# A 32-byte offset of the activations moved in front of the weights' halves

### What is the reference?

```python
# first block
h = rmsnorm(x, norm1_w[l])
proj = h @ w_in[l]              # pool, q, k, v, z, a, bt, xr, gr
...
x = x + mixed @ w_out[l]
x = x + conv_ffn(rmsnorm(x, norm2_w[l]), ffn_up[l], ffn_conv_w[l], ffn_down[l])
# two hybrid layers
h = _rmsnorm(x, g_pre)
u = h @ w_in                    # latents, b_q .. c_z, gate_logits
...
y = gates[:, :, 0] * (branches[0] @ w_branch[0])
for n in range(1, N_BRANCH):
    y = y + gates[:, :, n] * (branches[n] @ w_branch[n])
return y @ w_out
```

### What does the change do?

The eight-column tensor `h_offset`, 32 bytes in each partition and never read or written, is removed, and one of the same size, `w_offset`, is allocated before `w_hi`. Tensors lie one behind another in the order of allocation. So `w_hi`, `w_lo` and `x` begin 32 bytes later than before, and 32 bytes past a multiple of 64; `raw` stays on a multiple of 64; `h`, `mixed` and all behind them stay where they are, `h` and `mixed` 32 bytes past a multiple of 64 as before. No instruction is added, taken away or reordered.

```diff
         raw = sb("raw", [4, UNIT])
+        w_offset = sb("w_offset", 8)
         w_hi = sb("w_hi", [2, UNIT], F32R)
         w_lo = sb("w_lo", [2, UNIT], F32R)
         x = sb("x", [KT, SEQ])
-        h_offset = sb("h_offset", 8)
         h = sb("h", [KT, 2 * SEQ], F32R)
         mixed = sb("mixed", [KT, 2 * SEQ], F32R)
```

### What does the profiler show before the change?

The page is one execution under the profiler, slowest core; times in us unless marked ns, Lnnn a source line. Parts: engine busy times, 40 slices in busy tenths (PEclk is TensorE's granted clock), DMA queues, the critical chain, the costliest instruction groups (busy, mean ns, idle before and its releaser), DMA issues. The chain is left out here.

```text
span 3369.3 us, 73004 instructions
## 1 busy us (share of the span) xinstructions
PE 3324.0 (99%) x27834; PEld 3280.7 (97%) x27834; DVE 2177.4 (65%) x3568; ACT 1706.8 (51%) x2788; POOL 300.0 (9%) x314
## 2 busy tenths in 40 slices
PE   8999999999999999999999999999999999999999
PEld 7999999999999999899999999999899999999999
DVE  7667666656656666677656665665767765666665
ACT  5555644434434455655544554444655554554443
POOL 1010100000000025011002200001001100210000
PEclk9999999999999999999999999999999999999999
DMA  5234455555555554344455545554444445445554
GB/s 191 105 112 147 176 184 188 188 186 187 189 185 187 187 187 163 135 163 160 159 199 184 183 161 190 188 198 175 146 152 162 154 172 208 177 163 188 187 206 162
DMA packets 90622, 584.18 MB, mean 173 GB/s; under 512 B 10480, under 2 KB 11120, under 8 KB 28400
## 3 DMA queue, kind: packets, MB, share of 16 engines
q1 hardware_dynamic: 88992, 577.47, 47.8%
q0 software_dynamic: 1488, 4.72, 0.4%
HBM read 580.05 MB, written 2.10 MB: 173 GB/s over the span
## 5 line engine op out<-in xcount | busy, mean ns | idle before, releaser
L172 DVE TENSOR_TENSOR w_lo<-raw,w_hi 128x768 fp32r<-128x768 f32 (+5 forms) x1202 | 1371.2, 1152 | 418.7 <-ACT w_hi L161 411.7
L191 PE MATMUL bank<-h,w_hi 128*128 128x256 f32 x5216 | 1475.7, 283 | 19.0 <-DVE w_lo L172 12.5
L192 PE MATMUL bank<-h,w_hi 128*128 128x256 f32 x5216 | 1458.3, 280 | 0.0
L193 PE MATMUL bank<-h,w_lo 128*128 128x256 f32 x5216 | 1458.1, 280 | 0.0
L161 ACT ACTIVATE w_hi<-raw 128x768 fp32r<-128x768 f32 (+4 forms) x1190 | 1095.2, 968 | 617.7 <-PE bank L193 544.6
L191 PEld LDWEIGHTS bank<-h,w_hi 128*128 128x128 f32 x5216 | 983.1, 188 | 26.1 <-DVE w_lo L172 10.9
L192 PEld LDWEIGHTS bank<-h,w_hi 128*128 128x128 f32 x5216 | 983.3, 189 | 2.9 <-issue 1.9
L193 PEld LDWEIGHTS bank<-h,w_lo 128*128 128x128 f32 x5216 | 983.0, 188 | 0.0
L191 PE MATMUL bank<-mixed,w_hi 128*128 128x256 f32 x2272 | 634.5, 279 | 0.7 <-DVE w_lo L172 0.7
L192 PE MATMUL bank<-mixed,w_hi 128*128 128x256 f32 x2272 | 633.9, 279 | 0.0
L193 PE MATMUL bank<-mixed,w_lo 128*128 128x256 f32 x2272 | 633.9, 279 | 0.0
(11 more groups left out here) (405 smaller groups left out, 3279.1 us busy)
## 6 DMA issues: line engine op xcount, KB each, us to landing
raw<-in_w SPq DMA_DIRECT2D x485, 1024.0 KB, 4.8
raw<-in_w_br SPq DMA_DIRECT2D x96, 512.0 KB, 3.9
raw<-in_w_uq SPq DMA_DIRECT2D x8, 768.0 KB, 4.4
raw<-in_w_ukv SPq DMA_DIRECT2D x8, 512.0 KB, 3.4
bias_t<-in_bias POOLq DMA_DIRECT2D x16, 192.0 KB, 4.2
x<-in_x SPq DMA_DIRECT2D x4, 512.0 KB, 8.4
raw<-in_w_kr SPq DMA_DIRECT2D x4, 512.0 KB, 3.2
out_x<-x SPq DMA_DIRECT2D x3, 512.0 KB, 7.4
```

The source lines that it names most:

```text
L172: dve.tensor_tensor(w_lo[:, b % 2, c], raw[:, b, c], w_hi[:, b % 2, c].bitcast(F32), ALU.subtract).then_inc(S["lo_done"], 1)
L191: pe.matmul(o, w_hi[:, b % 2, c], a_hi, start=start and k == t0, stop=False)
L192: pe.matmul(o, w_hi[:, b % 2, c], a_lo, start=False, stop=False)
L193: last = pe.matmul(o, w_lo[:, b % 2, c], a_hi, start=False, stop=stop and k == t0 + nt - 1)
```

### What were the times without the change?

| | |
|---|---|
| time, median of 3 runs | 3374.11 us (3372.32 to 3380.14) |
| profiled execution | 3371.0 us, its span 3369.3 us |
| TensorE matmul busy | 3324.0 us, 99% of the span, 27834 instructions |
| TensorE weight load busy | 3280.7 us, 97% |
| VectorE / ScalarE busy | 2177.4 us (65%) / 1706.8 us (51%) |
| granted TensorE clock, mean | 0.998 of full |
| all DMA | 173 GB/s over the span |

### What did the forecast say?

The prediction took TensorE to bound the kernel, matmuls busy for 99% of the span. Its one term, 23904 x 1.5 ns or 36 us, added to 3374 us gave 3410 us, range 3371 to 3448 us.

### Faster or slower?

The edit cost 2.0% of the run time.

The kernel became slower: 3444.63 us (3444.41 to 3445.62, 4 runs) against 3377.12 us (3372.32 to 3384.64, 4 runs) of the kernel before, a ratio of 1.0199 with a 95% interval of 1.0184 to 1.0215, or 67.5 us. The time lies near the upper end of the stated range of 3371 to 3448 us. The loss is 1.9 times the 36 us of the prediction's sum, and 2.1 times the 32.9 us from 3377.12 to the 3410 us that it gave. Against the median of 13 later executions of the kernel before, 3373.8 us, it is 70.9 us.

The account below looks back on a forecast made before the run.

Parts of the forecast that it names:

- the prediction's sum: All stationary weight tiles of the main stream: 23904 matmuls x 1.5 ns is 36 us, all on the path setting the end.
- TensorE bounds the kernel: Whole kernel: matmuls busy for 99% of the span, so only the distance between two matmul starts can move the time.
- a stationary tile off a multiple of 64 costs 1.3 to 1.6 ns: Matmuls of 256 moving columns: claimed cost per stationary tile off a multiple of 64, whatever the moving operand's place.
- The price of 1.5 ns: Main stream: cost per matmul, taken from the 1.3 to 1.6 ns read from narrow projection and head_values against 116.7 ns.
- the right sign: Whole kernel: slower by over 0.2%, chance 0.70; within 0.2% had 0.22, faster by over 0.2% 0.08.
- the two slow samples: Narrow projection at 117.7 ns per start and head_values at 118.3 ns, against 116.7 ns with weights stationary on multiples of 64.
- head_values was to stay as it is: head_values, 1536 matmuls: it keeps its stationary h, always 32 past, so its pace of 118.3 ns should not change.
- stationary tiles at 32 cost nothing: Main stream, rival: slow streams have other causes, head_values loses 1.6 ns per matmul; about 3372 us, no separate chance given.
- two operands with the same remainder of 64 cost about 4 ns: Main stream, rival: 12 of 48 narrow-projection loads share remainders, 4 ns each, nearly 100 us here; no separate chance given.

### Why was the prediction wrong in size and in its reason?

- **What bounds the kernel.** The prediction said that TensorE bounds the kernel, so that nothing but the time from one matmul's start to the next could move the total. That held: with the same instructions TensorE's busy time rose by 77.4 us and the span by 73.6 us, while the time without a matmul went from 45.3 to 41.5 us, at a mean granted clock of 0.998 in both.
- **The main cause.** Call "distance" the place in a partition where the moving operand begins less that of the stationary one, modulo 128 bytes. The kernel became slower because the change made it 0 instead of 32 for the weights (stationary) and the activations (moving). At distance 0 a matmul of 256 columns started every 120.0 ns instead of every 116.7 ns; 23904 of them x 3.3 ns is 79 us. TensorE's busy time rose by 77.4 us, and the medians by 67.5 us (four executions of each kernel; 70.9 us against 13 later ones of the kernel before). It is the distance and not the place of either operand, as the table shows. With the weights left at 32 and the activations moved on by another 32 bytes, the kernel took 3374.7 us, as before the change; with both on a multiple of 128, and so again at distance 0, it took 3445.7 us. Both paces are also those of one unbroken stretch of 6910 starts in the two profiles: 806.17 us before, 829.19 us after.

| weights, activations (place modulo 128) | distance | short stretches of the main stream | stretch of 6910 starts | median time |
|---|---|---|---|---|
| 0, 32 (before) | 32 | 116.7 ns | 806.17 us, 116.7 ns | 3373.8 us (13 executions) |
| 32, 64 | 32 | 116.7 and 117.8 ns | 813.85 us, 117.8 ns (an execution of 3381.8 us) | 3374.7 us |
| 64, 96 | 32 | 116.9 ns | 806.17 us, 116.7 ns | 3379.9 us |
| 32, 32 (after) | 0 | 120.0 ns | 829.19 us, 120.0 ns | 3444.6 us |
| 0, 0 | 0 | 120.0 ns | 829.19 us, 120.0 ns | 3445.7 us |
| 64, 32 | 96 | 120.0 ns | 829.19 us, 120.0 ns | 3442.2 us |
| 0, 64 | 64 | 117.7 and 113.3 ns | 813.85 us, 117.8 ns | 3390.2 us |
| `w_hi` 0, `w_lo` 32, activations 96 | 96, 96, 64 | 117.9 ns | 813.84 us, 117.8 ns | 3395.3 us |

- **The step that failed.** The prediction held that a stationary tile off a multiple of 64 costs 1.3 to 1.6 ns, whatever the place of the moving operand, and its only term was 23904 x 1.5 ns = 36 us. Rule and size both failed: with every stationary weight tile 32 bytes past a multiple of 64 the kernel took 3374.7 us, no loss at all, and with every one on a multiple of 64 (place 64, activations at 32) it took 3442.2 us, the full loss. The price of 1.5 ns came from two streams: a narrow projection that mixes distances (its stationary tiles begin 48 bytes apart), and head_values, where the roles are exchanged (activations stationary, weights moving) and the distance was 96. It was carried to a stream that went to distance 0 throughout, and there the price was 3.3 ns. That the forecast had the right sign was luck: the two slow samples had other distances than 32, and the change happened to leave 32 as well; with the activations moved too, the rule would have forecast the same loss, and there was none.
- **head_values was to stay as it is.** It went from 118.3 to 120.0 ns, with its stationary operand untouched and its moving one moved by 32 bytes. This alone, in the trace after, says that the moving operand's place counts as well. On its 1536 matmuls that is 2.6 us. Its pace, too, goes with the distance: 118.3 ns at 96, both before the change and with weights and activations each 64 bytes later, and 120.0 ns at 0.
- **The rivals.** That stationary tiles at 32 cost nothing was said to give 3372 us. They cost nothing by themselves, but the activations would have had to move with them. That two operands with the same remainder of 64 cost about 4 ns, nearly 100 us in all, was named and set aside, because head_values was slow with different remainders. It was nearer in size (3.3 ns), and wrong as a rule: with weights at 0 and activations at 64, the same remainder, the kernel took 3390.2 us, and with weights at 64 and activations at 32, different remainders, 3442.2 us. One slow sample at distance 96 had been taken to refute that distance 0 is slow; both are.
- **What the Trainium skill says of it.** The page "SBUF — State Buffer", section "Who interferes with whom", gives TensorE two read ports that are independent, one for the moving operand and one for the weight load, and says that TensorE never waits on anyone. This case's traces do not agree as far as TensorE's own two streams go: the distance between their operands alone moved the pace between 116.7 and 120.0 ns. The page "TensorE: Matmul & The Clock Gate", section "Back-to-back issue gap", says that in a stream of weight loads and matmuls the spacing is set by both; the traces here agree in so far as moving the weights alone took the pace from 116.7 to 120.0 ns. Its 262 cycles for an isolated matmul of 256 columns (an estimate of 109 ns at 2.4 GHz) lie below each of the paces measured here.
- **What stays open.** Which part of the memory the two reads meet in was not shown; that they meet is read from the pace alone. From one weight tile to the next the full distance grows by 1.5 KB (512 bytes for the weights, 2 KB for the activations) while the pace stays, so multiples of 512 bytes make no difference; only 0, 32, 64 and 96 bytes beyond them were run, so that the pattern repeats after 128 bytes is an assumption. Distances 64 and 96 were run in the main stream from one pair of places each. Equal distances gave unequal paces with the roles exchanged: at 96, 118.3 ns in head_values and 120.0 ns in the main stream; at 32, 117.5 ns in the body of head_values read here and 116.7 ns. So what each operand's role adds is open too.

### What carries over to other kernels?

Where matmuls with a fresh weight tile each fill the time, the distance in a partition between the stationary and the moving buffer is a tuning knob of its own: 32 bytes of it were worth 2% here. Sweep it by whole runs, moving one of the two in small steps while the other stays, and judge the pair and never one address. To price an address effect, take the start-to-start time of a stream that has one pair of places throughout; an average over mixed places hides the size and the rule, here by half.

### What was not expected of the hardware?

- A stream can settle at different paces from the same addresses. In the kernel with weights at 0 and activations at 64, two bodies of head_values ran at 113.3 and 117.6 ns, and with the weights at 32 and the activations at 64 main streams ran at 116.7 and 117.8 ns. Once settled, the pace held: 6910 starts in a row took 117.78 ns each in that execution, and 116.67 ns each in the one profiled before the change, where the distance is the same. That one stretch is 7.7 us of difference. At distances 0 and 96 the executions of a kernel agreed within 1.3 us (3444.41 to 3445.62, 3445.02 to 3446.03, 3442.08 to 3442.69); at distance 32 they spread over 10 to 11 us (3371.84 to 3383.20, 3372.33 to 3382.25, 3372.66 to 3383.51). The three profiled executions at distance 32 fit that: TensorE was busy for 3324.0 us in one of 3371.0 us, for 3326.5 us in one of 3374.2 us, and for 3335.1 us in one of 3381.8 us. What picks the pace at the start of a stream was not tried.
- The quickest pace of all, 113.3 ns, appeared at a distance of 64, in a kernel that is slower as a whole: in head_values and in short stretches of the main stream (36 starts in 4.08 us). If the main stream could be held there, 23904 x 3.4 ns would be about 81 us; that is an estimate from these rows, and nothing here shows how to hold it.
